# A hybrid decoder step on one core: row norms tile by tile, late loads one block on, a projection in three rounded products, and the page loop written out

**Trace summary.** How to read it: one execution, slowest core, us unless ns; L and a number is a source line. 1 busy time by engine, 2 the same in 40 slices (tenths; PEclk the granted TensorE clock), 3 DMA queues, 4 the chain that set the end, 5 groups by cost and what they waited for, 6 DMA issues and landing times. The chain is left out here.

```text
span 1738.3 us, 29779 instructions
## 1 busy us (share of the span) xinstructions
PE 1546.8 (89%) x10156; PEld 1194.9 (69%) x10156; DVE 807.6 (46%) x1632; ACT 618.7 (36%) x1602; POOL 118.1 (7%) x213
## 2 busy tenths in 40 slices
PE   2999677629999999999999969999788999998999
PEld 1599534417877777777778746434434999998998
DVE  2311477765656465555557540433565222224221
ACT  3022233544555455455455430000214333334121
POOL 0000000021202021120202020000000000000000
PEclk8999886869999999999999987999899999999999
DMA  7022000022313132221313009045003332331331
GB/s 243 1 73 72 16 0 1 11 61 62 93 50 96 48 84 59 66 72 53 89 51 92 16 1 321 0 145 197 21 1 99 97 92 79 95 97 41 90 109 51
DMA packets 190602, 127.94 MB, mean 74 GB/s; under 512 B 49240, under 2 KB 176081, under 8 KB 190468
## 3 DMA queue, kind: packets, MB, share of 16 engines
q1 hardware_dynamic: 190476, 126.38, 24.9%
HBM read 120.05 MB, written 6.37 MB: 73 GB/s over the span
## 5 line engine op out<-in xcount | busy, mean ns | idle before, releaser
L1420 PE MATMUL bank<-keys_high,turned 128*128 128x512 f32 x1024 | 357.7, 409 | 7.8 <-issue 5.7
L1602 ACT ACTIVATE arena<-bank 128x512 f32<-128x512 f32 x256 | 153.2, 599 | 264.3 <-PE bank L1420 264.1
L1420 PEld LDWEIGHTS bank<-keys_high,turned 128*128 128x128 f32 x1024 | 193.1, 189 | 60.5 <-issue 13.5
L1828 DVE TENSOR_TENSOR turned<-bank,turned 128x256 fp32r<-128x256 f32 x258 | 109.4, 424 | 233.6 <-ACT turned L1595 233.1
L1420 PE MATMUL bank<-keys_low,turned 128*128 128x512 f32 x512 | 202.6, 396 | 0.0
L1834 DVE TENSOR_REDUCE arena<-arena 128x4 f32<-128x512 f32 x256 | 173.1, 676 | 0.0
L2436 PE MATMUL bank<-h_high,ffn_high 128*128 128x260 f32 x704 | 142.5, 284 | 3.0 <-DVE h_low L2494 3.0
L2436 PE MATMUL bank<-h_low,ffn_high 128*128 128x260 f32 x704 | 142.8, 284 | 0.0
L2436 PE MATMUL bank<-h_high,ffn_low 128*128 128x260 f32 x704 | 142.1, 284 | 0.0
L1910 PE MATMUL bank<-arena,yT 128*128 128x512 f32 (+1 forms) x240 | 121.4, 643 | 2.7 <-DMA arena<-in_w_mix_out 2.3
L2436 PEld LDWEIGHTS bank<-h_high,ffn_high 128*128 128x128 f32 x704 | 109.4, 190 | 3.1 <-issue 3.1
(11 more groups left out here) (460 smaller groups left out, 2622.8 us busy)
## 6 DMA issues: line engine op xcount, KB each, us to landing
arena<-in_cache_mla_ckv SPq DMA_DIRECT2D x256, 128.0 KB, 2.0
arena<-in_ffn_w_gate SPq DMA_DIRECT2D x22, 512.0 KB, 4.0
arena<-in_ffn_w_up SPq DMA_DIRECT2D x22, 512.0 KB, 5.1
arena<-in_ffn_w_down SPq DMA_DIRECT2D x16, 704.0 KB, 4.7
arena<-in_w_in SPq DMA_DIRECT2D x16, 512.0 KB, 3.8
arena<-in_cache_mla_kpe SPq DMA_DIRECT2D x256, 32.0 KB, 1.8
arena<-in_x_prompt SPq DMA_DIRECT2D x8, 512.0 KB, 6.5
arena<-in_w_mix_out SPq DMA_DIRECT2D x2, 2048.0 KB, 10.0
```

Of the source, the lines that this page charges most:

```text
L1420: last = nc.tensor.matmul(bank[2 + n % 2][:], t[:, (2 * part + k) * P:(2 * part + k + 1) * P], w[wpart][:, k, :], start=(m == 0), stop=(m ...
L1602: nc.scalar.activation(square[n % 2], keys[:], ACT.Square)
L1828: nc.vector.tensor_tensor(t[:, KL:2 * KL], bank[n % 2][:, 0:KL], t[:, 0:KL].bitcast(F32), ALU.subtract).then_inc(p_e, 1)
```

**Timings so far.**

- three runs, us: 1734.20, 1740.01 (median), 1742.57
- the profiled execution, us: 1740.14
- its span in the profile, us: 1738.3
- TensorE busy: 1546.8 us, 89%
- VectorE, ScalarE, GpSimd busy: 807.6, 618.7, 118.1 us
- mean granted clock of TensorE: 0.94

**Task.**

```python
h = rms_norm(x, norm_mix_g)                  # x * rsqrt(mean(x*x) + 1e-6) * g
qkv, gz, b, a, q_a, kv_a = split(h @ w_in)   # columns 1536, 512, 4, 4, 384, 320
...
def page_step(carry, phys):                  # for 8 sequences, 32 pages of 128 rows each
    c_blk, kp_blk = ckv_pool[phys], kpe_pool[phys]
    s = mla_scores(q_nope, q_pe, mla_keys(c_blk, p), kp_blk)   # keys are c_blk @ W, normalised
    return update(carry, s, c_blk), None     # running softmax over the pages
```

**Patch.**

**Norms.** ScalarE loads the table set with Ln and Exp ahead of the first square. After each tile's square it takes Ln and Exp of that tile's sum, and VectorE refines the result in three one-column instructions (one Newton step) whose last value enters the scaling as a second factor. ScalarE also rounds each finished tile of `hT` into `h_high`, and VectorE subtracts the first tile's; both were in the second block. The row tiles and the scaled rows lie elsewhere in the arena, and the clearing of `qkv`'s first three columns moves from the first to the second block.

**Loads.** `stage1_loads` ends with the tail weights. The ring's first four slices, the two larger weights and the 17 small loads are issued at the head of the second block (`stage2_loads`).

**Tail projection.** It is made like the ring's: ScalarE rounds the tail weights slice by slice (8 instructions of 712 columns), VectorE subtracts (8), and TensorE makes 240 rounded products in place of 80 fp32 ones. The first two pieces go k by k, interleaved, as slices become ready.

**Page loop.** The four `Fori` are Python loops: the eight sequences are written out, with constants where registers were.

```diff
@@ norm_transpose @@
+                log_exp(act)
                 act.wait_ge(ssq_set, 1)
                 for i, (x, rows, loaded) in enumerate(xs):
                     act.wait_ge(loaded, 16)
                     st(nc.scalar.activation(squares[0:rows, :], x[0:rows, :], ACT.Square, accum_out=ssq[0:rows, i:i + 1]))
-                st(nc.scalar.activation(ssq, ssq, ACT.Ln, scale=1.0 / DM, bias=eps[:]))
-                nc.scalar.activation(rstd, ssq, ACT.Exp, scale=-0.5).then_inc(s_rs, 1)
+                    st(nc.scalar.activation(rstd[0:rows, i:i + 1], ssq[0:rows, i:i + 1], ACT.Ln, scale=1.0 / DM, bias=eps[0:rows, :]))
+                    nc.scalar.activation(rstd[0:rows, i:i + 1], rstd[0:rows, i:i + 1], ACT.Exp, scale=-0.5).then_inc(s_rs, 1)
+                for i, (x, rows, loaded) in enumerate(xs):
+                    act.wait_ge(s_ev, 2 * i + 2)
+                    nc.scalar.activation(high(i, rows), dst[:, :, i * P:i * P + rows], ACT.Copy).then_inc(h_high_ready, 1)
...
-                    dve.wait_ge(s_rs, 1)
+                    dve.wait_ge(s_rs, i + 1)
+                    m, r, f = (small[0:rows, at_ + i:at_ + i + 1] for at_ in (0, 8, 16))
+                    st(nc.vector.tensor_scalar(m, m, 1.0 / DM, EPS, ALU.mult, ALU.add))
+                    st(nc.vector.scalar_tensor_tensor(f, r, r, m, ALU.mult, ALU.mult))
+                    st(nc.vector.tensor_scalar(f, f, -0.5, 1.5, ALU.mult, ALU.add))
...
-                    nc.vector.tensor_scalar(xn[0:rows, i % 2, :], x[0:rows, :], rstd[0:rows, i:i + 1], None, ALU.mult).then_inc(s_xn, 1)
+                    nc.vector.tensor_scalar(xn[0:rows, i % 2, :], x[0:rows, :], r, f, ALU.mult, ALU.mult).then_inc(s_xn, 1)
                     if i >= 1:
                         evacuate(i - 1)
                 evacuate(n - 1)
+                low(dve, 0)
@@ loads @@
         sp.dma_start(at(A_TAILW, KD, TAIL), w_in[:, :, CONV + H * HD:CONV + H * HD + TAIL]).then_inc(tail_w_in, 16)
+
+    def stage2_loads(sp):
         for s in range(4):
             sp.dma_start(ring[s], w_in[:, :, s * P:(s + 1) * P]).then_inc(ring_in[s], 16)
@@ tail projection, TensorE @@
+                for m, wp in enumerate((tail_high, tail_high, tail_low)):
+                    last = nc.tensor.matmul(bank[n % 4][0:rows, 0:wd], row_part(m, k, slice(t * P, t * P + rows)), part3(wp)[:, k, lo:lo + wd],
+                                            start=(k == 0 and m == 0), stop=(k == KD - 1 and m == 2))
+                return last
+
+            pe.wait_ge(h_split, 1)
+            for k in range(KD):
+                pe.wait_ge(t_split, k + 1)
+                for n in range(2):
+                    last = tail_products(n, k)
+                    if k == KD - 1:
+                        last.then_inc(tp_done, 1)
+            for n in range(2, len(TAILS)):
+                pe.wait_ge(h_split, TAILS[n][0] + 1)
                 if n >= 4:
                     pe.wait_ge(tp_free, n - 3)
                 for k in range(KD):
-                    last = nc.tensor.matmul(bank[n % 4][0:rows, 0:wd], hT[:, k, t * P:t * P + rows], tailw[:, k, lo:lo + wd],
-                                            start=(k == 0), stop=(k == KD - 1))
+                    last = tail_products(n, k)
                 last.then_inc(tp_done, 1)
@@ second block, ScalarE @@
-            nc.scalar.activation(h_high[:], hT.rearrange("p k n -> p (k n)"), ACT.Copy).then_inc(h_high_ready, 1)
+            act.wait_ge(tail_w_in, 16)
+            for k in range(KD):
+                nc.scalar.activation(part3(tail_high)[:, k, :], tailw[:, k, :], ACT.Copy).then_inc(t_high, 1)
@@ second block, VectorE @@
+            for k in range(KD):
+                dve.wait_ge(t_high, k + 1)
+                nc.vector.tensor_tensor(part3(tail_low)[:, k, :], tailw[:, k, :], part3(tail_high)[:, k, :].bitcast(F32),
+                                        ALU.subtract).then_inc(t_split, 1)
+            for t in range(1, 3):
+                split_rows(dve, t)
...
+                if t + 3 < NTA:
+                    split_rows(dve, t + 3)
@@ page loop, the same on PE, ACT, POOL and DVE @@
-            with pe.Fori(0, NB // 2) as i:
+            for i in range(NB // 2):
                 for r in range(2):
```

More of the change, by code:

```diff
@@ L280, in gain_row, with norm_transpose @@
         return io[name].rearrange("o n -> (o n)").partition_broadcast(P)
-    def norm_transpose(tag, xs, gain, dst, ready, extra_sync=None):
+    def norm_transpose(tag, xs, gain, dst, ready, extra_sync, high, low):
         n = len(xs)
-        xn = at(A_XN, 2, DM)
+        xn = at(A_XN0, 2, DM)
         squares = sq_scratch[tag]
@@ L291, in norm_transpose, with _ @@
         with nc.Block() as block:
[L292 to L295, removed]
+            @block.sync
+            def _(sp):
+                extra_sync(sp)
             @block.scalar
@@ L347, in build_in @@
     ssq_set = sem("sums_set")
-    xt = at(A_X, NTA, DM)
-    sq_scratch["mix"] = at(A_QA, DM)
+    A_XT, A_XN0 = 21120, 26816
+    xt = at(A_XT, NTA, DM)
+    sq_scratch["mix"] = at(A_XN0 + 2 * DM, DM)
     x_in = [sem(f"x_in{t}") for t in range(NTA)]
@@ L393, in build_in, with part3, high_rows, split_rows @@
     tiles = [(xt[:, t, :], P if t < NT else NB, x_in[t]) for t in range(NTA)]
-    norm_transpose("mix", tiles, g_mix, hT, (con_in, 32), stage1_loads)
+    K_CUT = 5
+    h_high = rounded("h_high", A_X, KD * TA)
+    h_low = [rounded("h_low0", A_X + KD * TA, K_CUT * TA), rounded("h_low1", A_RH + 4096, (KD - K_CUT) * TA)]
+    h_split, h_high_ready = sem("h_split"), sem("h_high")
+    def part3(x):
+        return x[:].rearrange("p (k n) -> p k n", k=KD)
+    def high_rows(t, rows):
+        return part3(h_high)[:, :, t * P:t * P + rows]
+    def split_rows(dve, t):
+        rows = slice(t * P, t * P + (P if t < NT else NB))
+        dve.wait_ge(h_high_ready, t + 1)
+        for part, (k0, k1) in zip(h_low, ((0, K_CUT), (K_CUT, KD))):
+            last = nc.vector.tensor_tensor(part[:].rearrange("p (k n) -> p k n", k=k1 - k0)[:, :, rows], hT[:, k0:k1, rows],
+                                           part3(h_high)[:, k0:k1, rows].bitcast(F32), ALU.subtract)
+        last.then_inc(h_split, 1)
+    norm_transpose("mix", tiles, g_mix, hT, (con_in, 32), stage1_loads, high_rows, split_rows)
     qkv = at(A_QKV, NCC, TAPS - 1 + T)
@@ L406, in build_in @@
     TAILS = [(t, a) for t in range(NTA) for a in range(2)]
-    K_CUT = 5
-    h_high = rounded("h_high", A_X, KD * TA)
-    h_low = [rounded("h_low0", A_X + KD * TA, K_CUT * TA), rounded("h_low1", A_RH + 4096, (KD - K_CUT) * TA)]
+    tail_low, tail_high = rounded("tail_low", A_TAILW, KD * TAIL), rounded("tail_high", A_QKV, KD * TAIL)
     ring_low = [rounded(f"ring_low{s}", A_RING + 1024 * s, KD * P) for s in range(4)]
     ring_high = [rounded(f"ring_high{s}", A_RH + 1024 * s, KD * P) for s in range(4)]
[L414 to L418, removed]
+    w_split, w_high = sem("ring_split"), sem("ring_high")
+    t_high, t_split = sem("tail_weights_high"), sem("tail_weights_split")
     def row_part(m, k, cols):
@@ L437, in _, with tail_products @@
         def _(pe):
-            pe.wait_ge(tail_w_in, 16)
-            for n, (t, a) in enumerate(TAILS):
+            def tail_products(n, k):
+                t, a = TAILS[n]
                 rows = P if t < NT else NB
                 lo, wd = ((0, 2 * H + QL), (2 * H + QL, KL + RO))[a]
+                for m, wp in enumerate((tail_high, tail_high, tail_low)):
[11 more added lines that the diff above has]
+                pe.wait_ge(h_split, TAILS[n][0] + 1)
                 if n >= 4:
@@ L1616, in _ @@
             take_high(1, 1)
-            with act.Fori(0, NB // 2) as i:
+            for i in range(NB // 2):
                 for r in range(2):
@@ L1703, in next_keys @@
                 nc.gpsimd.tensor_tensor(w_low[n][:], w_raw[n].rearrange("p k w -> p (k w)"), w_high[n][:].bitcast(F32), ALU.subtract).then_inc(w_ready, 1)
-            with pool.Fori(0, NB // 2) as i:
+            for i in range(NB // 2):
                 for r in range(2):
@@ L1837, in _ @@
             take(1, 1)
-            with dve.Fori(0, NB // 2) as i:
+            for i in range(NB // 2):
                 for r in range(2):
```

11 lines of the change are left out of this document (4 added, 7 removed).

**Estimate beforehand.** TensorE, busy 1546.8 of 1738.3 us, bounds the kernel, so only less work or fewer idle stretches there help. 1740.1 - 21.3 (start) - 11.1 (page loop) = 1707.7 us, range 1699 to 1717.

**Effect.** Run time went down by 2.2%.

| | before | after |
|---|---|---|
| median us | 1738.93 (1734.20 to 1742.57, 4 runs) | 1699.25 (1698.58 to 1700.40, 4 runs) |
| the profiled execution, us | 1740.14 | 1700.40 |
| its span | 1738.3 | 1698.6 |

The ratio is 0.9776, 95% interval 0.9753 to 0.9800: 2.2% faster, by 39.7 us in the medians. The forecast was 1707.7 us with a range of 1699 to 1717. The gain is 7.3 us larger than the 32.4 worked out. The question behind the result is therefore where those 7.3 us are.

A forecast was written before the change was run, and what follows sets the result against it.

The forecast's parts named there:

- The two parts that it worked out: Ring starting at 69.2 us, not 90.5, gains 21.3; page loop written out gains 11.1.
- What bounds the start: First block: SyncE's load issues close it at 39.24 us; after the change VectorE, started by the gain column, at 24.7.
- Tile steps: VectorE in the first block: per tile 1.4 us for three one-column steps and a scale, 1.3 for two evacuations.
- the rival of a 1.22 us scale: First block: two-operand scale takes 1.22 us, not 0.74; with clock and late ring loads, 1713.8 us; 12 in 100.
- Products: Tail projection: 120 products of 392 columns at 0.181 us and 120 of 320 at 0.148, 39.5 us.
- Half clock: Start of the tail projection: granted clock 0.50 for 3.5 us, as before the change, costing 1.7 us.
- Loop: Page loop's three back edges: idle 3.1, 2.9 and 1.7 us plus 3.4 for the slower clock, 11.1 us gained.
- registers' arithmetic: Page loop: it runs on the sequencers under TensorE's products, so removing it gains nothing.
- the rival in which they go: Page loop: waits behind registers' arithmetic, 3.2 + 2.3 = 5.5 us, go too, giving 1702.2 us; 10 in 100.
- Late code: Written-out page loop: new code pages come late, up to 4.8 us each for 44 pages, 1919 us; 4 in 100.
- The step that failed: Table set loaded ahead of the first square: counted in the first block only, no gain between ring and page loop.
- products at bare columns: Tail projection, lower bound: products at 2.4 GHz take 35.6 us, 3.9 less, counted into the range's low end.

The follow-up runs named there:

- b_late: Kernel before with the late loads alone (ring's first slices, two larger weights, 17 small loads issued in the second block): 1726.51 us, ratio 0.9898.
- b_table: Kernel before with ScalarE loading the table set with Ln and Exp before its first square, nothing else: 1735.84 us, ratio 0.9966.
- experiments 3 and 4: 3 is b_table; 4 is the changed kernel with the set with Exp alone loaded again at the third block's head: 1705.17 us, ratio 0.9794.
- loop-back experiment: Changed kernel with the page loop of four passes back on all four engines, nothing else undone: 1710.33 us, ratio 0.9841.

**Why the prediction was right, and where it was not.**

The two parts that it worked out, 21.3 and 11.1 us, measured 22.5 and 10.0. The time lay in the range, but a part of that was luck, told under "The range".

**What bounds the start.** Right in every link: SyncE's issues closed the first block before (`b_late` moved the ring by 11.7 with them alone), VectorE closes it after, and the gain column starts VectorE. Tile steps were put at 2.7 us and are 2.55; the scale with two operands takes 0.81, so the rival of a 1.22 us scale is out. The block ends at 23.5, not 24.7, and TensorE starts at 25.8, not 27.0.

**Products.** 120 pairs at 0.329 us were 39.5. Measured at full clock, a pair, one product of each width, takes 0.323 us (31.5 to 66.9 us of the span). The choice between the widths of neighbouring rows held. Half clock lasted 5.0 us of the tail, not 3.5, and so cost 2.5 and not 1.7. The two errors nearly cancel: from its first product to the end of its last the tail took 41.4 us, where 41.2 were worked out (39.5 + 1.7). The ring's 1.2 us, 68.0 against 69.2, are those of the start.

**Loop.** The sum of 11.1 was of idle time and clock at the three edges. Comparing the pages one by one, it is 11.2 that the edges gave (1.73, 2.97 and 3.12 on the crossing pages, 0.08, 1.65 and 1.65 on the next). That the forecast met this figure is luck in part: it was read from one execution, and the same sum is 6.7 us in `b_table` and 12.7 in `b_late`, with the same loop. The loop shortened by 10.0 and not 11.2, because other pages became longer: the loop's first page 5.68 instead of 5.27 (it has half clock for 4.2 us instead of 3.4), the seventh pages by 0.42 in all, and a page late in each sequence but the last, 2.05 to 2.11 or 2.09 to 2.15, by 0.45 in all. Why these last two grew is open. The prediction's claim that registers' arithmetic is worth nothing held: the two waits of the earlier trace rows, 3.2 and 2.3 us, are 3.2 and 2.7 after, so the rival in which they go did not come. Late code did not come either: no hole of over 1 us is left in the loop. The 44 packets of the earlier trace rows, which the prediction called TensorE's, are not told apart by engine in those rows.

**The step that failed** is a missing term. "One table load stands where three stood" was read as an edit of the first block. The set stays in place until another is asked for (loaded at 1.99 us, the next at 241.28), and six loads that stood between 187 and 246 us in the kernel before hung on it. The prediction put them at nothing. They are 4.3 us in the first comparison, and 5.4 and 5.1 in the stretch where they were tested alone (experiments 3 and 4). The other 3.0 us came behind the loop; the loop-back experiment puts them with the loop, in size, but their mechanism stays open.

**The range.** With the 4 to 5 us of tables the sum would have been 1703, and with the 3 behind the loop 1700. The range held the time, by 0.25 us, because its low end reached down for products at bare columns and for waits that would go, neither of which happened, and not for the cause that did: in that the hit is luck. A small slip besides: by its own cases the chance of a gain of over one half of a per cent adds up to 0.95, not 0.94.

**What to carry to other kernels.**

Where an edit changes a state that outlives its block (a table set, a clock), follow it through the whole program to the next instruction that changes it: in this kernel a third of a per cent lay there. A block closed by DMA issues is worth looking for by the end of the issuing queue, not by the transfers, and what such a queue hides must be counted again once it is gone (11.7 us alone, 15.5 with the other parts). A loop's taken branch should be charged on every engine: with TensorE alone freed of it, a third of the cost remained here. A price read from one execution needs a second one: the same loop took 621.8 to 626.7 us.

**What was not expected of the hardware.**

- A taken branch does not have one price. In the kernel before it took 1.57 us of TensorE's idle time once and 2.8 to 2.95 with a slower clock twice; in the changed kernel with the loop back it took two holes of 1.0 to 1.6 us some 3 us apart, three times, with the clock at full speed. With the same loop code, `b_table` had holes of 2.92, 1.62 and 1.46 us and no fall of the clock, and `b_late` 3.06, 3.04 and 1.68 with a fall at the first two.
- Unchanged code moves by up to 5 us between executions of different kernels (210.5 to 214.5 us for one stretch, 621.8 to 626.7 for another). A term of 2 or 3 us cannot be read from two traces cut at such a stretch; it took the pair of experiments 3 and 4.
- Half clock is not a fixed price at the start of a block: 3.5 us of the tail before, 5.0 after, 3.7 with the late loads alone, 6.1 with the preload alone.
